# Gate steps, attention scores and softmax ahead of the last key product, eleven weight places, row products in one piece, a split last slot

## The chip, the cores and the metric

The kernel runs on all 8 cores of one Trainium2 chip, each with its own 64 rows of the output and the whole set of weights. There is no traffic between cores. The time is that of the slowest core, in microseconds (us) of device time. "Faster" and "slower" compare it with the kernel before.

## What is computed

One transformer block in float32 on 512 frames of width 1024, with 16 meta tokens in front. Cut to what matters:

```python
a = rmsnorm(h, norm_mix_pre)
q_a, k_a, v_a, q_r, k_r, v_r, g_r, gate_a, gate_r = split(a @ w_in)
# A: attention over the own chunk of 64, the chunk before and the meta tokens, with a sink per head
o_a = softmax([q_a @ k_a.T * scale, sink]) @ v_a
# B: retention, 4 heads of 256, over all earlier frames; q_r, k_r are rotated
o_r = (q_r @ k_r.T * decay) @ v_r
o_r = silu(g_r) * o_r * rsqrt(mean(o_r ** 2) + EPS)
h = h + rmsnorm((sigmoid(gate_a) * o_a + sigmoid(gate_r) * o_r) @ w_out, norm_mix_post)
f = square(relu(rmsnorm(h, norm_ffn_pre) @ w_up)) @ w_down
out = h + rmsnorm(f, norm_ffn_post)
```

## The kernel before

**The stream.** Each core reads all weights, 66 slots of 1 MB, in the order in which they are used. A slot holds two steps, and a step is a 128 x 1024 piece of a weight matrix (`STEPS`). The kinds are K (keys of a retention head, two steps for each of four heads), qr (retention queries), kv (attention keys and values), qa (attention queries), g (gate of retention), ga and gr (the two merge gates), v, wo (output projection), up and dn (the feed-forward part, 32 steps each). SyncE issues all transfers in one queue (`load`, L350). A slot goes into a place in the on-chip memory. There are `RAW` = 12 places at first, one more from slot 26 (`KEYS_FREE`, in the memory of the split keys), two more from slot 31 (`SCORES_FREE`, in the memory of the rotated keys) and five more from slot 45 (`MIXER_FREE`). Before it issues a slot, SyncE waits until the last steps of the slot that had the place are done (`step_done`, which TensorE raises once per step). At slot 26 it also waits for `k_parts` = 4, that is until VectorE has taken the last key product from the accumulation banks, and issues the decay table first.

**The order of work.** TensorE's instructions are written out by hand. `step_products` does one step, and a table `aux` names what follows a step. The order of steps before is K0, four qr, K1, four qr, K2, kv, qa, K3, then g, ga, v, gr, wo, up, dn. The products of K and kv are split in three: the weight is cut in a high part (`w_hi`, ScalarE, L459) and a low part (`w_lo`, VectorE, L671), both in a place of their own or in the slot's place. ScalarE and VectorE have tables `aux` too, and run them behind the splits for the same step. A split for a step is made as far ahead as the two places of `w_hi` allow (`splits_ahead`): that of K3's first step stands in ScalarE's order at the last kv step, before `take_kv` (L508, L509), which takes keys and values for the turns at L934.

**Attention.** `turn_qa` (behind the first K3 step), `attention_scores` (L956, behind the fourth g step), then on VectorE `softmax_mask` (L722) and `softmax_max`, and on ScalarE `exps` (L528).

**Retention.** `ret_scores` (L969) needs all four rotated key heads (GpSimd's `rotate_k`, behind VectorE's `k_products`). `weaken` (L756, VectorE) multiplies the scores by the decay table, `turn_scores` (L978) turns them, `p_hi_part` (ScalarE, L566) and `p_lo_part` (VectorE, L762, L766) split them, and `ret_rows` (L990 to L999) multiplies them with the input rows, one call for each of five tiles of rows. Before, `ret_scores` stands behind the last g step, `turn_scores` behind the second ga step, and the five `ret_rows` behind ga steps 5, 6, 7 and 8 (the last two together). The v steps (L1161) multiply the result by the v weights.

**The end.** `by_side` does a group of steps with a tail: for the last `BY_SIDE` steps all products of the left 256 columns come first, then all of the right, so that the closing sums of the left can start. For dn the tail is 2 steps, which are the two of the last slot. Behind them stand the squares (ScalarE, L596), the sum over the two halves (TensorE, L1033), the power (GpSimd, L446), the closing operation in two halves (VectorE, L908) and two stores (L380).

**The start.** `first` holds the identity, the turned meta rows and the norm columns; `rows` holds the 512 input rows of the core in four tiles, of which tile 0 has its own rows. The first rows are turned by TensorE (L1080) as soon as they have landed.

Of the kernel before, what the change touches and what calls it, by code (L numbers as in the profile page):

```python
# [13 lines left out]
P = 128  # L14
D = 1024
# [18 lines left out]
RAW = 12  # L34
HI = 2
STEP = 1024

# [14 lines left out]
BY_SIDE = {"gr": 6, "wo": 4, "dn": 2}  # L52
# [27 lines left out]
KEYS_FREE, SCORES_FREE, MIXER_FREE = AT["g", 0, 0] // 2 + RAW, AT["ga", 0, 0] // 2 + RAW + 1, AT["wo", 0, 0] // 2 + RAW + 3  # L80
# [9 lines left out]
def hybrid_block(nc, small, w_first, x_rows, meta_rows, post_in, weights, cos_sin_in, decay_in, mask_in, out):  # L90
    ctx = ExitStack()
    with ctx:
# [15 lines left out]
        first = keep("first", [P, P + KT * META + 2 * KT])  # L108
        ident = first[:, 0:P]
        xm32 = first[:, P:P + KT * META].rearrange("p (f c) -> p f c", f=KT)  # L110
        cols = first[:, P + KT * META:].rearrange("p (n f) -> p n f", n=2)
# [10 lines left out]
        neg_half = keep("neg_half", [P, 2])  # L122
# [50 lines left out]
        m_in = m_buf("m_in", [META, D])  # L173

# [22 lines left out]
        prob = l_buf("prob", [P, UNITS, KEYS])  # L197
        soft = l_buf("soft", [P, 6, UNITS])
# [12 lines left out]
        first_landed, hi_ready, lo_ready, step_done = sem("first_landed"), sem("hi_ready"), sem("lo_ready"), sem("step_done")  # L211
        raw_landed = [sem(f"raw_landed{i}") for i in range(N_PLACES)]
        rows_landed = [sem(f"rows_landed{i}") for i in range(4)]
        small_landed, turned, first_hi = sem("small_landed"), sem("turned"), sem("first_hi")
# [53 lines left out]
        def arrival(s):  # L268

            place = SLOT_PLACE[s // 2]  # L270
            return (first_landed, 16) if s == 0 else (raw_landed[place], 16 * SLOT_PLACE[:s // 2 + 1].count(place))
# [12 lines left out]
        def xw32(i):  # L284
            return x_flat[:, D * i:D * (i + 1)].rearrange("p (f c) -> p f c", f=KT)

# [53 lines left out]
        def _(sp):  # L340
# [11 lines left out]
            def load_rows(i):  # L352
                sp.dma_start(rows[:, i, :], x_rows[i]).then_inc(rows_landed[i], 16)
# [18 lines left out]
            for slot in range(RAW, N_SLOTS):  # L372
# [12 lines left out]
        def _(pool):  # L385
# [11 lines left out]
            def make_constants():  # L397
                pool.wait_ge(small_landed, 16)
# [44 lines left out]
            nc.gpsimd.tensor_tensor(head_rs, head_rs, neg_half[:], ALU.pow).then_inc(head_pow, 1)  # L443
# [6 lines left out]
        def _(act):  # L450
# [26 lines left out]
            def first_weights(a):  # L477
                act.wait_ge(*arrival(0))
# [21 lines left out]
            def first_squares():  # L500
                act.wait_ge(xw_lo_ready, 4)
                squares(0, rows[:, 0, :], P, 0)
# [8 lines left out]
            def own_rows():  # L511
                for half in range(2):
                    last = nc.scalar.activation(x_own[half * Q:half * Q + Q, :], rows[OWN, 0, half * COLS:(half + 1) * COLS], ACT.Copy)
# [19 lines left out]
            def rows_hi(i):  # L533
                if i == 0:
                    act.wait_ge(step_done, AT["K", 3, 1] + 1)
                nc.scalar.activation(r_hi[:, i, :], rows[:, i, :], ACT.Copy).then_inc(r_hi_ready, 1)
# [75 lines left out]
            act.wait_ge(small_landed, 16)  # L612
# [15 lines left out]
            for i in range(2, 4):  # L628
# [6 lines left out]
                ("kv", 0, 3): [take_kv, own_rows] + [lambda i=i: squares(i + 1, rows[:, i, :], P, i) for i in range(1, 4)], ("K", 3, 0): [take_v_meta, take_qt],  # L635
# [738 lines left out]
```

## Time and profile before

| | |
|---|---|
| median of 3 runs | 236.24 us (235.94 to 237.16) |
| the profiled execution | 235.98 us, span of its slowest core (core 2) 234.5 us |
| spans of cores 0 to 7 | 233.3, 234.3, 234.5, 229.1, 234.0, 232.2, 233.7, 231.3 us |
| TensorE, VectorE, ScalarE, GpSimd busy | 90%, 31%, 24%, 12% of the span |
| moved | 73.19 MB, mean 312 GB/s |
| weight slots, issue to landing | median 20.4 us for 52 slots of `raw` |

The engines are PE (TensorE matmul), PEld (its weight load), DVE (VectorE), ACT (ScalarE), POOL (GpSimd) and SP (SyncE, which issues all transfers). A q behind a name is the engine's own queue of instructions. All rows are of core 2 unless another core is named. One float32 product is two rows of TensorE's matmuls.

### The profile page before, as it was taken

How to read it: one execution, taken by the hardware profiler on the slowest of the kernel's cores; microseconds unless marked ns; L12 is line 12 of the kernel's file. 1: busy time of each engine (PE TensorE's matmuls, PEld its weight loads, DVE VectorE, ACT ScalarE, POOL GpSimd, SP SyncE). 2: the span in 40 equal slices, each digit the busy share in tenths (PEclk: the TensorE clock that was granted, in tenths of full speed). 3: DMA queues.
4: the chain of work that ended last, by engine and by line, in shares of the span. 5: the costliest groups of instructions: out<-in, count | busy, mean ns of one | idle time of the engine just before them, and what ended most of it. 6: DMA issues, size and time to landing. Idle time of an engine off the chain costs nothing.

```text
span 234.5 us, 3868 instructions; the slowest of 8 cores (229.1 to 234.5 us)
## 1 busy us (share of the span) xinstructions
PE 211.7 (90%) x1482; PEld 138.2 (59%) x1482; DVE 73.1 (31%) x117; ACT 56.8 (24%) x114; POOL 28.0 (12%) x43
## 2 busy tenths in 40 slices
PE   5469999999999999999999999999999999856671
PEld 1359959969864399353878775643333266544340
DVE  0196363073293020987402023124221121000003
ACT  2373172121147421695003221211110110000000
POOL 1010046060360500700000001000000000000000
PEclk9997999999999999999999999999999999999997
DMA  4999999999999996599999999999999999999931
GB/s 92 296 332 331 334 356 338 335 340 338 348 342 358 302 328 217 174 298 303 345 338 352 342 344 351 335 345 351 352 323 365 335 321 299 356 333 351 376 162 45
DMA packets 11142, 73.19 MB, mean 312 GB/s; under 512 B 1250, under 2 KB 1762, under 8 KB 2804
## 3 DMA queue, kind: packets, MB, share of 16 engines
q1 hardware_dynamic: 11124, 72.94, 92.0%
q8 instruction: 12, 0.20, 0.4%
q14 instruction: 6, 0.05, 0.1%
HBM read 72.68 MB, written 0.26 MB: 311 GB/s over the span
## 4 chain that ended last, share of the span: by engine, by line
PE 72%; DMA 17%; SPq 5%; DVE 2%; ACT 2%; issue 1%; POOLq 0%; DVEq 0%; ACTq 0%
PE ps L1172 22%; PE ps L1073 20%; DMA raw_late<-in_weights 14%; PE ps L1191 7%; SPq L350 4%; DMA rows<-in_x_rows 3%; PE ps L1161 3%; PE ps L1080 2%; PE ps L990 2%; PE ps L991 2%; PE ps L992 2%; PE ps L969 2%; PE ps L1152 1%; PE ps L1155 1%; PE ps L923 1%
## 5 line engine op out<-in xcount | busy, mean ns | idle before, releaser
L1191 PE MATMUL ps<-raw,ut 128*64 128x256 f32 x192 | 22.8, 382 | 8.0 <-DMA raw<-in_weights 8.0
L1172 PE MATMUL ps<-raw,xo 128*64 128x512 f32 x128 | 30.1, 601 | 0.0
L1191 PEld LDWEIGHTS ps<-raw,ut 128*64 128x64 f32 x192 | 14.7, 137 | 16.2 <-issue 12.0
L671 DVE TENSOR_TENSOR w_lo<-raw,w_hi 128x1024 fp32r<-128x1024 f32 x12 | 17.3, 1453 | 13.5 <-ACT w_hi L459 13.5
L1073 PE MATMUL ps<-xw_hi,w_hi 128*128 128x264 f32 x128 | 18.9, 300 | 1.9 <-ACT w_hi L480 1.7
L1073 PEld LDWEIGHTS ps<-xw_hi,w_hi 128*128 128x128 f32 x128 | 17.0, 197 | 5.0 <-issue 5.0
L1073 PE MATMUL ps<-xw_lo,w_hi 128*128 128x264 f32 x128 | 17.0, 285 | 0.0
L1073 PE MATMUL ps<-xw_hi,w_lo 128*128 128x264 f32 x128 | 16.9, 285 | 0.0
L459 ACT ACTIVATE w_hi<-raw 128x1024 fp32r<-128x1024 f32 x11 | 11.5, 1056 | 20.5 <-PE ps L1073 16.1
L1172 PE MATMUL ps<-raw,fx 128*64 128x512 f32 x72 | 16.4, 596 | 0.0
L1172 PEld LDWEIGHTS ps<-raw,xo 128*64 128x64 f32 x128 | 8.2, 136 | 13.7 <-issue 12.7
L1073 PEld LDWEIGHTS ps<-xw_hi,w_lo 128*128 128x128 f32 x128 | 16.2, 188 | 0.0
L1073 PEld LDWEIGHTS ps<-xw_lo,w_hi 128*128 128x128 f32 x128 | 16.1, 188 | 0.0
L708 DVE TENSOR_TENSOR krot<-ps,cos_sin 128x528 f32<-128x528 f32 x8 | 5.6, 702 | 24.3 <-PE ps L1073 24.3
L446 POOL TENSOR_TENSOR stat<-stat,neg_half 128x1 f32<-128x1 f32 x3 | 1.6, 541 | 88.3 <-DVE stat L808 88.3
L900 DVE TENSOR_TENSOR y<-ps,post 128x256 f32<-128x256 f32 x1 | 0.4, 425 | 34.6 <-ACT u_nat L596 34.6
L413 POOL TENSOR_TENSOR krot<-krot,k_part 128x528 f32<-128x528 f32 x4 | 5.3, 1318 | 47.7 <-DVE k_part L710 47.7
L1172 PEld LDWEIGHTS ps<-raw,fx 128*64 128x64 f32 x72 | 4.9, 136 | 8.9 <-issue 8.7
L596 ACT ACTIVATE u_nat<-ps 128x256 f32<-128x256 f32 x2 | 0.8, 385 | 38.4 <-PE ps L1191 38.4
L990 PE MATMUL ps<-p_hi,r_hi 128*128 128x256 f32 x32 | 9.4, 293 | 0.0
L415 POOL TENSOR_TENSOR krot<-krot,k_part 128x528 f32<-128x528 f32 x4 | 9.2, 2304 | 0.0
L1172 PE MATMUL ps<-raw_late,fx 128*64 128x512 f32 x40 | 9.2, 597 | 0.0
(188 smaller groups left out, 289.5 us busy)
## 6 DMA issues: line engine op xcount, KB each, us to landing
raw<-in_weights SPq DMA_DIRECT2D x52, 1024.0 KB, 20.4
raw_late<-in_weights SPq DMA_DIRECT2D x6, 1024.0 KB, 21.8
raw_krot<-in_weights SPq DMA_DIRECT2D x4, 1024.0 KB, 25.0
raw_hi<-in_weights SPq DMA_DIRECT2D x3, 1024.0 KB, 12.4
rows<-in_x_rows SPq DMA_DIRECT2D x4, 512.0 KB, 9.7
raw<-in_w_first SPq DMA_DIRECT2D x2, 512.0 KB, 10.2
cos_sin<-in_cos_sin SPq DMA_DIRECT2D x1, 528.0 KB, 12.5
decay<-in_decay SPq DMA_DIRECT2D x1, 528.0 KB, 7.5
```

The lines of the kernel that those rows point to most:

```text
L350: sp.dma_start(raw_slot(slot).rearrange("p a c -> p (a c)"), weights[slot]).then_inc(raw_landed[SLOT_PLACE[slot]], 16)
L413: nc.gpsimd.tensor_tensor(krot[:, 2 * hd, :], krot[:, 2 * hd, :], k_part[:, 0], ALU.subtract)
L415: nc.gpsimd.tensor_tensor(krot[:, 2 * hd + 1, :], krot[:, 2 * hd + 1, :], k_part[:, 1], ALU.add).then_inc(krot_ready, 1)
L459: nc.scalar.activation(hi_of(s), raw_of(s), ACT.Copy).then_inc(hi_ready, 1)
L671: nc.vector.tensor_tensor(lo_of(s), raw_of(s), f32(hi_of(s)), ALU.subtract).then_inc(lo_ready, 1)
L708: nc.vector.tensor_tensor(krot[:, 2 * hd + e].rearrange("p (a c) -> p a c", a=2), key_ps[0], cos_sin[:, e].rearrange("p (a c) -> p a c", a ...
L969: last = mm(ps[u * Q:u * Q + Q, 4 + n, 0:HALF], qrot[:, f, :], krot[:, f, c * HALF:(c + 1) * HALF], start=e == 0, stop=e == 1)
L990: mm(pa_ps(f), r_hi[:, t, x], p_hi[:, t, :], start=t == 0 and f % 2 == 0, stop=False, skip_group_check=True)
L1073: last = mm(key_ps[part][:, n, :], wk[:, k * P:(k + 1) * P], x[:, k, n * HALF:(n + 1) * HALF], start=n_pass == 0 and k == 0, stop=n_pass = ...
L1161: last = mm(dst, pa[:, part, 2 * s_half + u, :], w[:, s_half * COLS + u * 256:s_half * COLS + u * 256 + 256], start=part == 0 and u == 0, ...
L1172: last = mm(bank(g)[half * Q:half * Q + Q], x[:, part, :], w[:, half * COLS:(half + 1) * COLS], start=s == FIRST[g], stop=s == LAST[g])
L1191: last = mm(dst[half * Q:half * Q + Q], x[:, part, :], w[:, at:at + 2 * P], start=s == FIRST[kind, idx], stop=s == LAST[kind, idx])
```

## The change

- Steps: the eight g steps come ahead of K3, in TensorE's order and in the stream. K3 is now slot 17 instead of 13.
- `turn_qa` follows the first g step, and `attention_scores` still the fourth; since the g steps are ahead of K3, so are the scores, the mask and the softmax. The scores use the banks that the K products use, so K3 waits for `masked` and the scores only for three heads of `k_parts`.
- `ret_scores` goes behind the fifth ga step, `turn_scores` behind the seventh, all five `ret_rows` behind the eighth.
- `RAW` is 11. The memory goes to `prob` and `soft`, which are now live while the split inputs still are. The later places come from slots 29, 34 and 44.
- `first` and tile 0 of the rows arrive in one transfer, `head` (5,184 bytes a partition); the first weight step arrives in two.
- The last slot arrives in three transfers: its first step, then the left and the right columns of its last step, each with a semaphore. The tail of dn is one step. The closing operation and the store are in one piece.

```diff
-RAW = 12
+RAW = 11
...
-                         ("qa", 0, range(KT)), ("K", 3, range(2)), ("g", 0, range(KT)), ("ga", 0, range(KT)), ("v", 0, range(KT)), ("gr", 0, range(KT))):
+                         ("qa", 0, range(KT)), ("g", 0, range(KT)), ("K", 3, range(2)), ("ga", 0, range(KT)), ("v", 0, range(KT)), ("gr", 0, range(KT))):
...
-BY_SIDE = {"gr": 6, "wo": 4, "dn": 2}
+BY_SIDE = {"gr": 6, "wo": 4, "dn": 1}
...
-KEYS_FREE, SCORES_FREE, MIXER_FREE = AT["g", 0, 0] // 2 + RAW, AT["ga", 0, 0] // 2 + RAW + 1, AT["wo", 0, 0] // 2 + RAW + 3
+KEYS_FREE, SCORES_FREE, MIXER_FREE = AT["ga", 0, 0] // 2 + RAW, AT["v", 0, 0] // 2 + RAW + 1, AT["wo", 0, 0] // 2 + RAW + 3
...
             sp.dma_start(post_src[:], post_in).then_inc(post_landed, 16)
-            sp.dma_start(first[:], small).then_inc(small_landed, 16)
-            load_rows(0)
+            sp.dma_start(head[:], head_in).then_inc(rows_landed[0], 16)
             load_rows(1)
-            sp.dma_start(raw[:, 0, 0, :], w_first[0]).then_inc(first_landed, 16)
+            for a in range(2):
+                sp.dma_start(raw[:, 0, 0, 512 * a:512 * a + 512], w_first[0][:, 512 * a:512 * a + 512]).then_inc(first_landed[a], 16)
...
-            for c in range(2):
-                sp.wait_ge(o_ready, c + 1)
-                sp.dma_start(out[:, 256 * c:256 * c + 256], y[:, 256 * c:256 * c + 256]).then_inc(stored, 16)
-            sp.wait_ge(stored, 16 * 2)
+            slot = N_SLOTS - 1
+            sp.wait_ge(step_done, 2 * SLOT_TENANT[slot] + 2)
+            sp.dma_start(raw_slot(slot)[:, 0, :], weights[slot][:, 0:STEP]).then_inc(raw_landed[SLOT_PLACE[slot]], 16)
+            for side in range(2):
+                sp.dma_start(raw_slot(slot)[:, 1, :].rearrange("p (h c) -> p h c", h=2)[:, :, SIDES[side]],
+                             weights[slot][:, STEP:].rearrange("p (h c) -> p h c", h=2)[:, :, SIDES[side]]).then_inc(last_landed[side], 16)
+            sp.wait_ge(o_ready, 1)
+            sp.dma_start(out, y[:]).then_inc(stored, 16)
+            sp.wait_ge(stored, 16)
...
             def attention_scores():
-                pe.wait_ge(k_parts, RH)
+                pe.wait_ge(k_parts, RH - 1)
...
             def ret_scores():
                 pe.wait_ge(krot_ready, RH)
                 pe.wait_ge(qrot_ready, 1)
-                pe.wait_ge(masked, 1)
+                pe.wait_ge(k_parts, RH)
...
                     if part == 0:
                         pe.wait_ge(k_parts, idx)
+                    if part == 0 and idx == 3:
+                        pe.wait_ge(masked, 1)
...
+                if s == N_STEPS - 1:
+                    pe.wait_ge(last_landed[side], 16)
```

**TensorE from the meta values to the row products.** Before, with K3 as the six rows of L1073 (L918 is `turn_qa`, L956 the attention scores, L969 the retention scores, L978 their turning, L990 the first row product):

```order
L940 MATMUL ps<-kv_m,const 16x256
L1172 MATMUL ps<-raw,xo 64x512 x8
L1073 MATMUL ps<-xw_hi,w_hi 128x264 x16
...
L918 MATMUL ps<-first,q_nat 128x128 x4
...
L1172 MATMUL ps<-raw,xo 64x512 x8
L956 MATMUL ps<-kt,qt 64x144 x16
L1172 MATMUL ps<-raw,xo 64x512 x8
L969 MATMUL ps<-krot,qrot 64x264 x16
L1172 MATMUL ps<-raw,xo 64x512 x4
L978 MATMUL ps<-first,p_sb 128x128 x8
...
L1172 MATMUL ps<-raw,xo 64x512 x6
```

The changed kernel, the same stretch (the lines are 13 or 11 further down; L1084 is K3):

```order
L1185 MATMUL ps<-raw,xo 64x512 x10
L929 MATMUL ps<-head,q_nat 128x128 x4
L1185 MATMUL ps<-raw,xo 64x512 x6
L967 MATMUL ps<-kt,qt 64x144 x16
L1185 MATMUL ps<-raw,xo 64x512 x8
L1084 MATMUL ps<-xw_hi,w_hi 128x264 x16
...
L1185 MATMUL ps<-raw,xo 64x512 x10
L980 MATMUL ps<-krot,qrot 64x264 x16
L1185 MATMUL ps<-raw,xo 64x512 x4
L989 MATMUL ps<-head,p_sb 128x128 x8
...
L1185 MATMUL ps<-raw,xo 64x512 x2
```

A step is two products (x2). K3 moved behind all eight g steps and the attention scores; one ga step (x2) instead of three (x6) now stands between the turning and the row products, and none inside them.

**SyncE, the weight slots up to the decay table.** Before (L371 is the mask, L376 decay; the first row of L350 ends at slot 11, the second at slot 25):

```order
L371 DMA late_in<-in_mask 128x152
L350 DMA raw<-in_weights 128x2048 x14
L376 DMA decay<-in_decay 128x1056
L350 DMA raw_hi<-in_weights 128x2048
L350 DMA raw<-in_weights 128x2048 x4
```

The changed kernel:

```order
L379 DMA late_in<-in_mask 128x152
L358 DMA raw<-in_weights 128x2048 x18
L384 DMA decay<-in_decay 128x1056
L358 DMA raw_hi<-in_weights 128x2048
L358 DMA raw<-in_weights 128x2048 x4
```

Decay, and the wait for K3's last product with it, is now behind slot 28 (11 + 18 slots) instead of slot 25.

## Rows read from the trace of the kernel before

**Rows 1.** Windows: us; busy us of PE, PEld, DVE, ACT, POOL; PEclk; DMA share; GB/s.

```profile
3.00:4.00 1.00, 1.00 (x2) 0.48 (x3) 0.03 (x1) 0.00 (x0) 0.00 (x0) 1.00 0.59 134
...
90.00:96.00 6.00, 6.00 (x42) 4.35 (x43) 2.11 (x4) 2.25 (x3) 0.64 (x1) 1.00 0.24 97
96.00:102.00 6.00, 6.00 (x56) 2.43 (x54) 5.77 (x8) 3.71 (x4) 4.07 (x4) 1.00 0.92 287
...
188.00:229.00 41.00, 31.83 (x267) 20.08 (x265) 2.34 (x4) 1.20 (x4) 0.00 (x0) 1.00 0.90 311
```

**Rows 2.** Chain that ended last, in order of time: start us, us, what.

```profile
93.65 3.58 PE ps L1172 x16
97.23 1.14 PE ps L956 x32
...
107.23 1.24 PE ps L978 x10
...
194.53 32.26 DMA raw_late<-in_weights
...
226.92 1.96 PE ps L1191 x16
```

**Rows 3.** Line L350, single issues: duration ns, start us; issue to landing us.

```profile
L350 SPq DMA_DIRECT2D raw<-in_weights x1: 327/327/327, 50.1 to 50.1; - x1
...
DMA to landing us min/median/max: 21.8/21.8/21.8
...
L350 SPq DMA_DIRECT2D raw<-in_weights x1: 328/328/328, 81.4 to 81.4; - x1
...
DMA to landing us min/median/max: 12.1/12.1/12.1
...
L350 SPq DMA_DIRECT2D raw<-in_weights x1: 328/328/328, 93.7 to 93.7; - x1
...
DMA to landing us min/median/max: 7.3/7.3/7.3
...
L350 SPq DMA_DIRECT2D raw<-in_weights x1: 328/328/328, 129.8 to 129.8; - x1
...
DMA to landing us min/median/max: 11.3/11.3/11.3
```

**Rows 4.** Timeline of ScalarE around 70 us: start us, us, instruction [idle before].

```profile
70.07 1.06 ACT L459 ACTIVATE w_hi<-raw 128x1024 fp32r<-128x1024 f32 x1 [1.86 <-PE ps L1155]
72.36 0.69 ACT L508 ACTIVATE kv_nat<-ps,stat 128x512 f32<-128x512 f32 x1 [1.23 <-PE ps L1155]
72.95 0.67 ACT L509 ACTIVATE kv_m<-ps,stat 48x512 f32<-48x512 f32 x1
```

**Rows 5.** Line L350 on core 6, single issues, as in rows 3.

```profile
L350 SPq DMA_DIRECT2D raw<-in_weights x1: 328/328/328, 47.8 to 47.8; - x1
...
DMA to landing us min/median/max: 24.7/24.7/24.7
...
L350 SPq DMA_DIRECT2D raw<-in_weights x1: 328/328/328, 91.4 to 91.4; - x1
...
DMA to landing us min/median/max: 6.2/6.2/6.2
...
L350 SPq DMA_DIRECT2D raw<-in_weights x1: 328/328/328, 127.5 to 127.5; - x1
...
DMA to landing us min/median/max: 12.4/12.4/12.4
```

**Rows 6.** Timeline of TensorE on core 6, the first turn of the keys.

```profile
71.79 0.33 PE L934 MATMUL ps<-first,kv_nat 128*128 128x128 f32 x1
```

**Rows 7.** Line L350 on core 0, the issue at 91.5 us.

```profile
DMA to landing us min/median/max: 4.7/4.7/4.7
```

**Rows 8.** Timeline of VectorE: the first decay products, the last low part.

```profile
104.25 1.11 DVE L756 TENSOR_TENSOR p_sb<-ps,decay 128x264 f32<-128x264 f32 x3 [0.52 <-DMA decay<-in_decay]
...
110.18 0.47 DVE L766 SCALAR_TENSOR_TENSOR p_pack<-ps,stat,p_pack 16x256 fp32r<-16x256 f32 x1 [0.23 <-ACT p_pack L570]
```

More of the change, by code:

```diff
@@ L87, with hybrid_block @@
 STAT_COL = {"recent": 0, "old": 1, "meta": 4}
-def hybrid_block(nc, small, w_first, x_rows, meta_rows, post_in, weights, cos_sin_in, decay_in, mask_in, out):
+def hybrid_block(nc, head_in, w_first, x_rows, meta_rows, post_in, weights, cos_sin_in, decay_in, mask_in, out):
     ctx = ExitStack()
@@ L121, in hybrid_block @@
         row_ms, row_rs = stat[:, 32:37], stat[:, 37:40]
-        neg_half = keep("neg_half", [P, 2])
+        neg_half = keep("neg_half", [P, 8])
+        with ExitStack() as arriving:
+            head = arriving.enter_context(nc.sbuf_tensor("head", [P, HEAD + D], F32))
+        first = keep("first", [P, HEAD])
+        ident = head[:, 0:P]
+        xm32 = head[:, P:P + KT * META].rearrange("p (f c) -> p f c", f=KT)
+        cols = head[:, P + KT * META:HEAD].rearrange("p (n f) -> p n f", n=2)
         mixer = ExitStack()
@@ L270, in arrival @@
             place = SLOT_PLACE[s // 2]
-            return (first_landed, 16) if s == 0 else (raw_landed[place], 16 * SLOT_PLACE[:s // 2 + 1].count(place))
+            return (raw_landed[place], 16 * SLOT_PLACE[:s // 2 + 1].count(place))
         def split_count(s):
@@ L285, in xw32, with row_tile @@
             return x_flat[:, D * i:D * (i + 1)].rearrange("p (f c) -> p f c", f=KT)
+        def row_tile(i):
+            return rows[:, i, :] if i else head[:, HEAD:]
         def turned_ps(i):
@@ L371, in _ @@
             sp.dma_start(late_in[:], mask_in).then_inc(late_landed, 16)
-            for slot in range(RAW, N_SLOTS):
+            for slot in range(RAW, N_SLOTS - 1):
                 if slot == KEYS_FREE:
@@ L501, in first_squares @@
                 act.wait_ge(xw_lo_ready, 4)
-                squares(0, rows[:, 0, :], P, 0)
+                squares(0, head[:, HEAD:], P, 0)
                 squares(1, m_in[:], META, 4)
@@ L512, in own_rows @@
                 for half in range(2):
-                    last = nc.scalar.activation(x_own[half * Q:half * Q + Q, :], rows[OWN, 0, half * COLS:(half + 1) * COLS], ACT.Copy)
+                    last = nc.scalar.activation(x_own[half * Q:half * Q + Q, :], head[OWN, HEAD + half * COLS:HEAD + (half + 1) * COLS], ACT.Copy)
                 last.then_inc(x_own_ready, 1)
@@ L905, in _ @@
             dve.wait_ge(y_ready, 4)
-            for c in range(2):
-                half = slice(256 * c, 256 * c + 256)
-                nc.vector.scalar_tensor_tensor(out=y[:, half], in0=y[:, half], scalar=row_rs[:, 2:3], in1=h[:, half], op0=ALU.mult, op1=ALU.add).then_inc(o_ready, 1)
+            nc.vector.scalar_tensor_tensor(out=y[:], in0=y[:], scalar=row_rs[:, 2:3], in1=h[:], op0=ALU.mult, op1=ALU.add).then_inc(o_ready, 1)
         @block.tensor
@@ L1079, in turn_rows @@
                 for f in range(KT):
-                    last = nc.tensor.transpose(turned_ps(i)[:, f, :], rows[:, i, f * P:(f + 1) * P], ident)
+                    last = nc.tensor.transpose(turned_ps(i)[:, f, :], row_tile(i)[:, f * P:(f + 1) * P], ident)
                     if f % 4 == 3:
@@ L1354 @@
     sinks = np.repeat(np.asarray(attn_sinks)[0].reshape(2, UNITS), Q, axis=0)
+    small = np.concatenate([np.eye(P, dtype=np.float32), turned(np.asarray(meta_tokens)), norm_cols], axis=1)
     shared = {
-        "small": np.ascontiguousarray(np.concatenate([np.eye(P, dtype=np.float32), turned(np.asarray(meta_tokens)), norm_cols], axis=1)),
         "meta_rows": np.ascontiguousarray(meta_tokens),
@@ L1368 @@
         rows[2 * Q + OLD - n_old:] = frames[0:n_old]
-        given = {**shared, "x_rows": rows.reshape(4, P, D), **tables(core, sinks)}
+        given = {**shared, "head": np.ascontiguousarray(np.concatenate([small, rows[0:P]], axis=1)), "x_rows": np.ascontiguousarray(rows[P:].reshape(3, P, D)), **tables(core, sinks)}
         maps.append({f"in_{n}": a for n, a in given.items()})
```

50 lines of the change are left out of this document (24 added, 26 removed).

## The prediction

> **What bounds the kernel now.** I read the windows first, then the chain of waits, then the issues of the weight slots one by one. A slot is 1 MB and holds two steps; I number slots in the order of the stream, 0 to 65. TensorE is busy nearly everywhere, yet the end is not its own: in the last 41 us it works 31.83 us, so about 9.2 us of it is waiting [rows 1]. The chain says for what. The last slot is issued at 194.53, lands 32.26 us later, and behind it stand only 1.96 us of products and the closing steps [rows 2]. So the transfers set the end, and the question is where they stood still. They did so once: in 90 to 96 us their share is 0.24 at 97 GB/s, and the next window moves 287 [rows 1]. The issues show why. Slot 24 is issued at 81.4 and lands 12.1 us later, at 93.5; slot 25 waits for the last key product K3, whose end at 93.65 frees its place. It is issued at 93.7 and lands 7.3 us later, at 101.0, where a full queue would have landed it at about 96.6 [rows 3]. With slots landing every 3.06 us ((226.8 - 141.1) / 28, from slot 37 to slot 65 [rows 2, 3]) that is over 4 us lost. A slot of 1.05 MB every 3.06 us is 343 GB/s, so the 287 cost some more while the flow builds up again. All that is lost in transfers comes back at the end one for one, as long as TensorE has its 9.2 us to spare.
>
> So an edit counts by two things: whether a slot's place comes free in time, and what stands behind the last landing.
>
> **The edits, one by one.** (a) *K3 behind the gate steps.* TensorE's work up to the end of K3 grows by eight gate steps and the attention scores. Four gate steps take 3.58 us, so eight take 7.16; the scores take 1.14 [rows 2]. K3 then ends at 93.65 + 8.3 = 101.95 on core 2. The two scores and the softmax cost the path nothing more: between scores and K3 stand four gate steps (3.6 us), the same cover that the mask on VectorE had before. If that cover is too short, K3 starts later by the difference.
>
> (b) *K3's weights come four slots later in the stream, but ScalarE's split copy of them still stands ahead of its two copies of keys and values.* This is a wait that no row of before shows, as the weights had landed by then. Now they are in slot 17. Its landing is read from the slot that stood in that rank: issued 50.1, landed 21.8 us later, 71.9 [rows 3]. The split copy then runs from 72.0 for 1.06 us instead of from 70.07, and the two copies follow in 1.26 us (72.36 to 73.62) and end at 74.4 [rows 4]. On core 2 TensorE asked for them at about 74.1, so it waits 0.4 us. On core 6 the same slot lands at 47.8 + 24.7 = 72.5, the copies end at 74.9, and TensorE wants them at 71.79: 3.1 us [rows 5, 6]. Bounds: 0 (landed early) to 3.5. K3's end is then 102.35 on core 2 and 91.4 + 8.3 + 3.1 = 102.8 on core 6 [rows 5].
>
> (c) *Eleven places.* A place is now freed by the slot eleven earlier. Up to slot 27 the queue stays full or within half a microsecond of it: slots 24 to 27 wait for gate steps, which are done by 102 - 12 = 90 us (K3 takes the 12 up to 93.65, since slot 24 was freed by the step ahead of it at 81.4). Slot 28 waits for K3. The queue runs dry at about 93.5 + 3 x 3.06 = 102.7 and slot 28 is issued at 102.4, so there is a hole, but only of the time that a restart takes (4.7 us on core 0, 6.2 on core 6, 7.3 on core 2 from issue to landing [rows 3, 5, 7]) less one slot's 3.06: 1.6 to 4.2 us, in place of the over 4 us of before. Alone this would gain some 2 us.
>
> (d) *Row products in one piece.* Before, six gate-A steps stand between the turning of the scores and the end of the row products; each pair frees a slot on the way. Now one stands there, and the products of all five tiles follow with no slot freed. I price TensorE's way from the end of K3 to the end of the second value step, which frees slot 36's place. Before, the turning starts at 107.2 and the slot behind the two value steps is issued at 129.8 [rows 2, 3], 22.6 us; less six gate-A steps (5.6 us, by 3.58 for four and a little more inside the row products) leaves 17.0. Two waits appear. The decay table is issued only when K3's last product is taken, and the weakening of the scores began at 104.25, with VectorE idle for the table, 10.6 us after K3's end [rows 8]. That was hidden; now TensorE reaches the turning at about K3 + 10.7, and it can start only after four such operations (three took 1.11 us), at K3 + 12.1: 1.4 us. And the small parts of the scores that the row products need come 3.5 us after the turning starts (107.2 to 110.18 + 0.47 [rows 8]); 1.24 us of turning and a single gate-A step cover 2.1 of them: 1.4 us more. So value step 2 ends at K3 + 12.1 + 17.0 + 3.5 - 1.24 = K3 + 31.3 us; with both waits hidden it would be 27.8 (129.8 - 93.65 less 8.3). I take 31.3 and 31.0 for core 6, whose decay came a little sooner.
>
> Slot 36 is thus issued at 133.65 on core 2 and 133.8 on core 6. The queue has only slots up to 35: from slot 28 at 108 on, seven slots and the half-size decay table at 3.1 us each land the last at about 131.5. It is dry, and a second hole opens: slot 36 lands a restart later, 6.0 us on core 2 (between its own 7.3 and core 0's 4.7) and 6.2 on core 6, and slot 37 another 3.1 us: 142.8 and 143.1. Before, slot 37 landed at 129.8 + 11.3 = 141.1 and at 127.5 + 12.4 = 139.9 [rows 3, 5]. So the flow is **late** by 1.7 us on core 2 and 3.2 on core 6. Behind that the frees come about as fast as the slots land, and (c) no longer matters, since this hole swallows it. The shift reaches the end whole. TensorE's own lateness there, 133.6 - 129.8 = 3.8 us, fits into its 9.2.
>
> (e) *The end.* Of 1.96 us of products behind the last landing (16 rows, two steps of both sides) [rows 2], 4 rows remain, 0.5 us: 1.46 gained. Against it the last two pieces go in runs of 1 KB. The nearest row is the start, where the input with 1,088-byte runs moves: 134 GB/s at a share of 0.59, or 227 GB/s for full engines [rows 1]. By it 0.5 MB takes 2.3 instead of 1.5 us, 0.8 lost; by no difference at all, 0. I take 0.3. One store of 256 KB in place of two, and one closing operation in place of two, I cost at 0.1 gained, bounds 0.3 either way. Together -1.2, from -1.7 to -0.4. The Trainium skill (DMA: Bandwidth & Descriptors, Specifications) sets the least transfer for line rate at 512 B. By that rule the 1 KB pieces cost nothing and this term would be -1.5.
>
> (f) *The head.* Identity, meta rows and the first rows come in one transfer, the first weights in two. The start waits for the first rows; the small input no longer precedes them, but what was made from it (ScalarE's and VectorE's small copies) now starts with them and is covered by the first four turns. I take 0, from -0.5 to +0.3. What it gained for TensorE would be lost again at the wait of (b), which is tied to a landing.
>
> **Sum.** The profiled execution took 235.98 us with core 2 at 234.5 and core 6 at 233.7. Core 2: 234.5 + 1.7 - 1.2 = 235.0. Core 6: 233.7 + 3.2 - 1.2 = 235.7, now the slowest. That is 1.2 us above the old slowest span; against the median of the runs shown, 236.24, **237.4**, of which I take off 0.1 for the head: **237.3 us**.
>
> **The rivals.** *The covers hold (faster).* K3's weights land in time, the decay table comes with slot 28 in its first half, and TensorE is at value step 2 by 101.95 + 27.8 = 129.75. With a restart of 4.7 us slot 37 lands at 137.6 instead of 141.1, -3.5; with the end's -1.5 the time is 231.3, and with half of it 234. For: on core 2 the wait of (b) is only 0.4 us, and a transfer that starts well can be 2.6 us quicker than on core 2. Against: core 6's landing of slot 17's rank, and the wait for decay, which stands in a row already.
>
> *A quick restart.* My price of a lone slot, 6.0 to 6.2 us, may be too high on the slow cores: core 0 shows 4.7 [rows 7]. At 4.7 everywhere the sum falls by 1.5, to 235.8. The Trainium skill (DMA: Bandwidth & Descriptors, Anatomy of one DMA) fits a transfer as about 2.0 us plus bytes over 436 GB/s, for the queue that GpSimd drives. By that, an estimate, 1 MB alone would take 4.4 us; core 0's row agrees nearly, core 2's 7.3 does not.
>
> *Two slow recoveries (slower).* After the hole of before the next window moved 287 GB/s [rows 1], not 343: 6 x (1 - 287 / 343) = 1.0 us. Now there are two holes, and the second is the one that counts; if it restarts at core 2's 7.3 us on all cores (+1.1) and recovers as slowly (+1.0), the time is 239.4. It decides from the point where slot 36 is issued after slot 35 has landed, about 131.5 us. If the issue comes before 127, this rival is dead.
>
> *The change does not do what it says*: the hole is not removed but moved behind the row products. That is my forecast's own mechanism.
>
> **Chances.** The forecast, 236.2 to 238.6: 0.50, split evenly by the line between the same and slower. Covers hold: 0.20, nearly all faster. Quick restart: 0.12, nearly all within. Slow recoveries: 0.18, slower. Faster by over 0.5% (about what a measurement of this kernel can tell from no change) 0.22; within 0.35; slower 0.43. The range that should hold the time 8 times in 10 goes from 234.0, the middle of the first rival, to 239.8, past the last.
>
> **What would show it.** Right: the windows show a low transfer share near 102 to 106 us and again near 131 to 137, and full between 91 and 97; TensorE waits ahead of the turned keys at about 74, ahead of the turned scores with VectorE waiting for decay, and ahead of the row products; 4 matmul rows stand behind the last landing. Wrong: slot 36 issued while slots are still queued, or no second low window. Then the end comes earlier by what this hole was priced at. If TensorE waits for weights before 190 us, the place count is short elsewhere and all of this is too low.

## The result, and the profile after

| | before | after |
|---|---|---|
| median, beside each other | 236.09 us | 242.58 us |
| ratio | | 1.021 (1.016 to 1.026) |
| the profiled execution | 235.98 us | 241.81 us |
| its slowest span | 234.5 us (core 2) | 240.3 us (core 1) |

The changed kernel is slower by 2.1% (1.6 to 2.6). By that ratio its time is about 241 us; I had forecast slower with 0.43, but 237.3 us and at most 239.8.

The median is that of four executions (239.55, 241.81, 243.35 and 253.70 us); some executions, here and below, are slow, most of them because neighbouring cores have a mean granted clock of 0.87 to 0.92, so ratios go by the fast ones (here 241.81 and 239.55) and mean spans by the cores that kept the clock.

The list of spans is the first thing to read, for it already splits the cores in two kinds:

```profile
core 0: 238.0 us, clock 0.978
core 1: 240.3 us, clock 0.983
core 2: 235.4 us, clock 0.994
core 3: 239.6 us, clock 0.983
core 4: 237.3 us, clock 0.979
core 5: 235.2 us, clock 0.987
core 6: 239.3 us, clock 0.982
core 7: 238.7 us, clock 0.983
```

Cores 2 and 5 end near the forecast (235.0 for core 2), the six others 2 to 5 us later. For core 2 that is luck, as its own paragraph on the prediction shows below. What parts the two kinds lies at 72 to 84 us. On core 1, the answer to [rows 4] and [rows 6] (timeline: start us, us, engine, line, instruction, idle before it and what ended that):

```profile
72.26 1.06 ACT L472 ACTIVATE w_hi<-raw 128x1024 fp32r<-128x1024 f32 x1 [6.53 <-DMA raw<-in_weights]
...
73.79 0.67 ACT L522 ACTIVATE kv_m<-ps,stat 48x512 f32<-48x512 f32 x1
74.61 0.30 PE L945 MATMUL ps<-head,kv_nat 128*128 128x128 f32 x1 [2.89 <-ACT kv_m L522]
76.20 3.68 PE L1185 MATMUL ps<-raw,xo 128*64 128x512 f32 x8
```

The first three rows, with one left out, are the wait that the prediction describes: ScalarE is idle for 6.53 us until K3's weights have landed, splits them, and only then takes the keys and values that TensorE has been waiting for since 71.7. The last row is what the prediction lacks. Eight matmul rows took 3.68 us; in [rows 2] sixteen took 3.58. The windows show the reason (us; busy us of PE, PEld, DVE, ACT, POOL; PEclk; DMA share; GB/s):

```profile
72.00:74.00 2.00, 0.00 (x0) 0.00 (x0) 0.58 (x1) 1.74 (x3) 0.00 (x0) 1.00 0.95 340
...
76.00:78.00 2.00, 2.00 (x8) 0.73 (x9) 0.54 (x2) 1.85 (x3) 0.77 (x2) 0.50 0.93 360
78.00:80.00 2.00, 2.00 (x7) 0.32 (x4) 0.00 (x0) 1.37 (x4) 1.40 (x6) 0.50 0.34 143
80.00:82.00 2.00, 2.00 (x6) 0.51 (x6) 0.00 (x0) 0.00 (x0) 0.80 (x3) 0.54 0.43 70
```

Behind the wait the granted clock is 0.50, which is 1.2 GHz of the 2.4, up to about 82 us. PE counts as busy for all of it, so neither its busy time nor the list of waits tells. The DMA share falls at 78 to 82, as the places that the qa steps free come free late, by the wait and by the slow steps. Core 2, whose wait was 0.82 us, has no such stretch:

```profile
76.00:78.00 2.00, 2.00 (x10) 0.63 (x10) 0.00 (x0) 1.49 (x4) 1.40 (x6) 1.00 1.07 311
```

The waits are 2.93, 2.89, 0.82, 2.68, 2.21, 1.51, 3.25 and 3.35 us on cores 0 to 7. The clock stayed at 1.00 on cores 2 and 5 alone.

The two holes, the answer to [rows 1], on core 1:

```profile
102.00:108.00 6.00, 6.00 (x43) 4.60 (x44) 1.71 (x3) 1.86 (x2) 0.25 (x1) 1.00 0.64 232
...
130.00:140.00 10.00, 9.63 (x85) 7.90 (x86) 1.66 (x4) 2.11 (x5) 0.00 (x0) 1.00 0.76 265
```

Ahead of the first the share is 1.02 (96 to 102 us), between them 1.00 (114 to 130). They are where the prediction has them, but the second is not quite the one that it describes. The prediction has slot 36 issued 2 us after slot 35 has landed. On cores 2 and 5 slot 36 was issued 0.8 to 1.1 us after that landing, on cores 0 and 3 about with it, and on cores 1, 4, 6 and 7 ahead of it, by 0.6 to 1.4 us (on core 1 at 135.8 us, with slot 35 landing at 136.9). The queue was down to its last slot there and not dry, so the hole is spread more thinly. Single issues of the weight slots on core 1, the answer to [rows 3], the slot behind K3 and the one behind value step 2:

```profile
L358 SPq DMA_DIRECT2D raw<-in_weights x1: 328/328/328, 106.1 to 106.1; - x1
...
DMA to landing us min/median/max: 5.7/5.7/5.7
...
L358 SPq DMA_DIRECT2D raw<-in_weights x1: 328/328/328, 135.8 to 135.8; - x1
...
DMA to landing us min/median/max: 6.4/6.4/6.4
```

The stretch from K3 to the row products, the answer to [rows 8] (same columns as the timeline above):

```profile
111.67 3.78 PE L980 MATMUL ps<-krot,qrot 128*64 128x264 f32 x32 [1.19 <-POOL krot L428]
...
120.84 0.36 PE L1001 MATMUL ps<-p_hi,r_hi 128*128 128x256 f32 x1 [1.42 <-DVE p_pack L779]
```

There are two waits, but one is another than I named: TensorE waits 1.19 us ahead of the retention scores for GpSimd's last rotated keys, and not ahead of their turning for the decay table. That wait for the keys came first and hid the other. The wait for the small parts is 1.42 us, as priced.

And the end, the chain of core 1 (start us, us, what) beside [rows 2]:

```profile
198.14 32.66 DMA raw_late<-in_weights
230.94 3.26 PE ps L1206 x28
```

This is slot 64. The three transfers of slot 65 land at 231.9, 232.6 and 233.3 us, and the products end 0.9 us behind the last of them.

### The profile page after: what moved, and what is told of

Its sections match the earlier page's. It is cut to its first block, busy times and chain, and to the rows that moved or that the text cites. A ratio compares the mean times of both kernels' runs of the same rounds, so it can differ in the third digit from the quotient of the medians.

```text
span 240.3 us, 3871 instructions; the slowest of 8 cores (235.2 to 240.3 us)
## 1 busy us (share of the span) xinstructions
PE 214.2 (89%) x1482; PEld 139.5 (58%) x1482; DVE 71.8 (30%) x116; ACT 56.5 (24%) x114; POOL 28.0 (12%) x43
## 4 chain that ended last, share of the span: by engine, by line
PE 57%; DMA 22%; SPq 12%; issue 3%; ACT 2%; DVE 1%; POOL 1%; POOLq 0%; ACTq 0%; DVEq 0%
PE ps L1084 21%; DMA raw_late<-in_weights 14%; SPq L358 11%; PE ps L1185 11%; PE ps L1206 7%; DMA raw<-in_weights 5%; DMA rows<-in_x_rows 3%; PE ps L1174 3%; PE ps L1001 2%; PE ps L1002 2%; PE ps L1003 2%; PE ps L980 2%; PE ps L1091 1%; POOL krot L428 1%; PE ps L934 1%
## 5 line engine op out<-in xcount | busy, mean ns | idle before, releaser
L1185 PE MATMUL ps<-raw,xo 128*64 128x512 f32 x128 | 31.9, 637 | 0.0
L1206 PE MATMUL ps<-raw,ut 128*64 128x256 f32 x160 | 19.1, 382 | 5.4 <-DMA raw<-in_weights 5.4
L1084 PE MATMUL ps<-xw_hi,w_hi 128*128 128x264 f32 x128 | 19.2, 306 | 1.4 <-ACT w_hi L493 1.4
L1084 PEld LDWEIGHTS ps<-xw_hi,w_hi 128*128 128x128 f32 x128 | 17.7, 205 | 4.3 <-issue 4.2
L1206 PEld LDWEIGHTS ps<-raw,ut 128*64 128x64 f32 x160 | 12.1, 137 | 12.2 <-issue 8.6
L1185 PEld LDWEIGHTS ps<-raw,xo 128*64 128x64 f32 x128 | 8.9, 145 | 15.9 <-issue 15.4
L1084 PE MATMUL ps<-xw_lo,w_hi 128*128 128x264 f32 x128 | 17.0, 285 | 0.0
L1084 PE MATMUL ps<-xw_hi,w_lo 128*128 128x264 f32 x128 | 16.9, 284 | 0.0
L1084 PEld LDWEIGHTS ps<-xw_hi,w_lo 128*128 128x128 f32 x128 | 16.2, 188 | 0.0
L1084 PEld LDWEIGHTS ps<-xw_lo,w_hi 128*128 128x128 f32 x128 | 16.2, 188 | 0.0
L1185 PE MATMUL ps<-raw,fx 128*64 128x512 f32 x64 | 14.8, 598 | 0.0
L1002 PE MATMUL ps<-p_lo,r_hi 128*128 128x256 f32 x32 | 9.0, 281 | 0.0
L1003 PE MATMUL ps<-p_hi,rows_low 128*128 128x256 f32 x32 | 9.0, 281 | 0.0
```

Source lines behind the costliest of these rows:

```text
L1002: mm(pa_ps(f), r_hi[:, t, x], p_lo[:, t, :], start=False, stop=False, skip_group_check=True)
L1003: last = mm(pa_ps(f), rows_low[:, t, x], p_hi[:, t, :], start=False, stop=False, skip_group_check=True)
L1084: last = mm(key_ps[part][:, n, :], wk[:, k * P:(k + 1) * P], x[:, k, n * HALF:(n + 1) * HALF], start=n_pass == 0 and k == 0, stop=n_pass = ...
L1185: last = mm(bank(g)[half * Q:half * Q + Q], x[:, part, :], w[:, half * COLS:(half + 1) * COLS], start=s == FIRST[g], stop=s == LAST[g])
L1206: last = mm(dst[half * Q:half * Q + Q], x[:, part, :], w[:, at:at + 2 * P], start=s == FIRST[kind, idx], stop=s == LAST[kind, idx])
```

## The experiments

Theory A: the wait at the keys costs its length and the half clock behind it, and both reach the end through K3; beside it the changed kernel has one weight place too few. Rival B: this wait does nothing, as K3 and the row products are bound by transfers; the loss is from one piece or from the new start and end.

**The changed kernel again** (`e0_after`), as the base of the next ones.

> The changed kernel once more, beside the three below. Theory A (TensorE's wait for keys and values, and the half clock behind it, make the second hole in the transfers deeper): about 1.02 of before, again cores whose wait is over 2 us at clock 0.5 for some us behind it, and these the late ones. Rival B (the late state is one of transfers that are slower as such): cores late without a longer wait.

Mean span 238.3 us, that of the kernel before on the same chip 232.6: 5.7 us. In its profile the waits at the keys are 1.83 to 4.03 us, and the granted clock fell behind them on all eight cores, which cost 1.7 us on three of them and 2.6 to 3.2 on five. None was late without such a wait.

**Keys and values ahead of the split of K3** (`e1_keys_first`). ScalarE takes them before it waits for slot 17 (long lines are cut at their ends in this and the next excerpts):

```diff
             for s, step in enumerate(STEPS[:AT["wo", 0, 0]]):
+                if step == ("kv", 0, 3):
+                    take_kv()
                 split_until(splits_ahead(s))
...
-("kv", 0, 3): [take_kv, own_rows] +
+("kv", 0, 3): [own_rows] +
```

> The changed kernel with one edit: ScalarE takes keys and values ahead of the split copy of K3's first step. Theory A: TensorE's idle time before the first turn of the keys falls from 2.9 us to under 0.9, the clock stays 1.00 there, K3 ends some 5 us sooner on the late cores (101 instead of 106 us), the second hole moves with it, and the time is 235.5 to 237.5, ratio 0.995 to 1.005. Rival B (the place count and the row products in one piece cost it whatever happens at the keys): K3 sooner, but slot 36 hardly so, ratio 1.015 to 1.02.

238.76 us, ratio 1.008 (1.005 to 1.012); mean span 234.2 us. So 4.1 us of the 5.7 are gone. The time is still above the expected 235.5 to 237.5: the other 1.6 us belong to the rest of the change. The same place on core 1, where the split of K3 now follows at 72.60 and nobody waits for it:

```profile
71.73 0.67 ACT L522 ACTIVATE kv_m<-ps,stat 48x512 f32<-48x512 f32 x1
72.85 0.33 PE L947 MATMUL ps<-head,kv_nat 128*128 128x128 f32 x1
```

Both holes stay (windows, same columns as above):

```profile
102.00:108.00 6.00, 4.82 (x30) 1.99 (x28) 3.28 (x5) 3.74 (x5) 4.70 (x4) 1.00 0.70 260
...
130.00:140.00 10.00, 10.00 (x138) 7.70 (x136) 0.61 (x2) 2.18 (x3) 0.00 (x0) 1.00 0.79 241
```

Rival B falls. From the issue that the last kv step frees to the one that K3 frees, this kernel takes 28.25 us on most cores (28.2 to 28.8 on all). The changed kernel takes 29.1 and 29.8 on cores 2 and 5, and 32.8 to 34.5 on the others. What is over 28.25 less the core's wait is 0.04 and 0.06 us on cores 2 and 5, 1.6 on core 0, and 2.9 to 3.2 on cores 1, 3, 4, 6 and 7. That is what the low clock costs.

**The wait kept, TensorE busy in it** (`e5_busy_wait`): 26 transposes of the identity into a free bank ahead of the wait.

```diff
             def turn_keys():
+                pe.wait_ge(q_parts, 1)
+                for _ in range(26):
+                    nc.tensor.transpose(turn_ps[:, 0:P], ident, ident)
                 pe.wait_ge(kv_ready, 1)
```

> The changed kernel with 26 transposes of the identity, about 3 us at full clock, ahead of the wait for keys and values; they compute nothing that is used. It tells the wait from the clock. Theory A, clock part: TensorE is idle for under 1 us in place of 2.9, the granted clock stays 1.00 behind it, the turns start at the same time as in the changed kernel, and K3 ends about 2.4 us sooner; ratio about 1.01. Rival C (the wait alone costs, the clock is only a sign): K3 ends as late as in the changed kernel, ratio 1.02.

Mean span 236.5 us, 1.8 less than `e0_after`. The same two issues lie 31.3 us apart on average, 2.5 less than in `e0_after` (2.4 was expected; rival C had none). On core 1 the transposes fill the gap, and the clock stays, as it does on all eight cores:

```profile
71.88 3.06 PE L944 MATMUL ps<-head 128*128 128x128 f32 x26
```

```profile
76.00:78.00 2.00, 2.00 (x10) 0.47 (x10) 0.53 (x2) 1.71 (x5) 1.04 (x4) 1.00 0.95 365
```

Work that computes nothing made the kernel faster. Of the 4.1 us that the wait cost, 1.8 were the clock, and the rest the delay itself.

**The wait alone, in the kernel before** (`e10_before_wait_short`, `e11_before_wait_long`). TensorE has 0.45 us of slack at this place on every core of the kernel before. ScalarE repeats its copy two and five times, so nothing but the wait is new:

```diff
                 act.wait_ge(step_done, LAST[g] + 1)
+                for i in range(2):
+                    nc.scalar.activation(kv_nat[:], bank(g), ACT.Copy, scale=rstd[:, 0:1]).then_inc(spent, 1)
+                    act.wait_ge(spent, i + 1)
```

> The kernel before with two more ScalarE copies of the values ahead of the copy that TensorE waits for. TensorE had 0.45 us of slack there on every core, the copies take 0.7 to 0.9 us each, so it waits about 1.1 us at the turns of the keys. Theory (a wait of this length leaves the granted clock at 1.00, a longer one halves it): clock 1.00 at 74 to 84 us, K3 ends 1.1 us later, slot 25 is issued 1.1 us later, and the time is 0.5 to 1.1 us longer, ratio 1.002 to 1.005. Rival (the wait is absorbed ahead of K3 or at the end): ratio 1.000. Rival (any wait there costs clock): over 2 us, ratio 1.009.

> The same with five more copies: TensorE waits 3.0 to 3.9 us, the length it waits in the changed kernel. Theory: the granted clock is 0.50 for about 5 us behind the wait, which costs 1.5 to 2.7 us beside it; K3 ends 5 to 6 us later, the hole behind slot 24 grows by that, and the time is 4.5 to 6 us longer, ratio 1.019 to 1.025. Rival (the wait alone counts): 3.0 to 3.9 us, ratio 1.013 to 1.016, with the clock at 1.00. Rival (TensorE's slack at the end takes it): under 1.005.

Short: 237.70 us, ratio 1.009 (1.007 to 1.012). Long: 242.39 us, ratio 1.030 (1.027 to 1.033). Both cost more than I expected. The short one took the time of the rival by which any wait there costs clock, and on three of eight cores it did. The short wait is the same on all cores, 1.19 us, but not what follows. Core 0 and core 1 in turn, first the wait, then the window around it, then the two issues that stand before and behind K3:

```profile
72.84 0.30 PE L938 MATMUL ps<-first,kv_nat 128*128 128x128 f32 x1 [1.19 <-ACT kv_m L513]
...
72.00:86.00 14.00, 13.16 (x68) 7.06 (x69) 1.68 (x2) 7.29 (x13) 2.96 (x9) 0.88 0.99 315
...
71.74 0.33 SPq L351 DMA_DIRECT2D raw<-in_weights  x1
94.07 0.33 SPq L351 DMA_DIRECT2D raw<-in_weights  x1
```

```profile
72.62 0.30 PE L938 MATMUL ps<-first,kv_nat 128*128 128x128 f32 x1 [1.19 <-ACT kv_m L513]
...
72.00:86.00 14.00, 13.38 (x83) 8.78 (x84) 1.68 (x2) 7.07 (x12) 2.94 (x9) 1.00 1.00 328
...
71.52 0.33 SPq L351 DMA_DIRECT2D raw<-in_weights  x1
92.26 0.33 SPq L351 DMA_DIRECT2D raw<-in_weights  x1
```

The two issues lie 22.33 us apart on core 0 and 20.74 on core 1; in the kernel before they lie 19.5 apart on every core. The wait accounts for 1.24, the clock for another 1.6. Cores 5 and 7 did as core 0 did, the other five as core 1. So the clock can fall behind a wait of 1.19 us, and whether it does differs from core to core in one execution. The long wait is 3.53 us, and the clock fell on all eight:

```profile
75.50 0.30 PE L938 MATMUL ps<-first,kv_nat 128*128 128x128 f32 x1 [3.53 <-ACT kv_m L513]
...
72.00:86.00 14.00, 10.50 (x34) 3.56 (x35) 0.46 (x1) 7.80 (x14) 2.94 (x9) 0.76 0.83 295
...
72.05 0.33 SPq L351 DMA_DIRECT2D raw<-in_weights  x1
98.26 0.33 SPq L351 DMA_DIRECT2D raw<-in_weights  x1
```

On core 1 the two issues are 26.21 us apart, 6.7 over before: 3.6 of wait and 3.1 of clock. Over the cores the clock cost 1.6 twice and 2.7 to 3.1 six times. The mean distance of the two issues grew by 1.8 and 6.2 us in the two kernels, and the mean span by 2.1 (234.6 against 232.5) and 6.2 us (238.7). A delay ahead of K3 reaches the end one for one, and the slack of TensorE near the end takes none of it.

The length of a wait does not tell whether the clock falls. Between 200 and 228 us the kernel before has waits of up to 1.9 us for its weights, with the clock at 1.00. In `e2_before_end` (below) four waits there are over 2 us: behind one of 2.04 us the clock fell to 0.54 (core 4, at 218 us), behind those of 2.02, 2.28 and 2.33 us it stayed at 1.00. The one of 2.28 us, on core 6, with the window behind it:

```profile
220.39 1.95 PE L1197 MATMUL ps<-raw,ut 128*64 128x256 f32 x16 [2.28 <-DMA raw<-in_weights]
...
220.00:222.00 2.00, 1.61 (x16) 1.26 (x16) 0.00 (x0) 0.00 (x0) 0.00 (x0) 1.00 0.93 295
```

What else it takes stays open.

**The parts of the change alone, in the kernel before.** The end (`e2_before_end`: last slot in three transfers, tail of one step, one closing operation, one store), eleven places (`e3_before_raw11`), row products in one piece (`e6_before_one_piece`), and the last two together (`e7_raw11_one_piece`):

```diff
-RAW = 12
+RAW = 11
```

```diff
-                ("ga", 0, 4): [lambda: ret_rows(0)], ("ga", 0, 5): [lambda: ret_rows(1)], ("ga", 0, 6): [lambda: ret_rows(2)],
-                ("ga", 0, 7): [lambda: ret_rows(3), lambda: ret_rows(4)],
+                ("ga", 0, 7): [lambda: ret_rows(0), lambda: ret_rows(1), lambda: ret_rows(2), lambda: ret_rows(3), lambda: ret_rows(4)],
```

> The kernel before with the end edits alone (last slot in three transfers, a tail of one step, one closing operation, one store). By the prediction's term: 1.2 us less (0.4 to 1.7), ratio 0.995, and 4 matmul rows in place of 16 behind the last landing. Rival: the 1 KB pieces land so much later that nothing is left, ratio 1.000.

> The kernel before with 11 places in place of 12 and nothing else. Theory A (holes open where a place is freed too late): slot 24 now waits for K3 in place of slot 25, so the one hole is a slot (3.1 us) deeper, and spans grow by about 3 us, ratio 1.013. Rival E (a place more or less is hidden, since the hole is ended by K3 and not by the number of places): 1.000 to 1.003.

> The kernel before with the five row products in one piece behind the last gate-A step. Theory A: slot 37 is issued at the same time as before, since the same work stands ahead of value step 2, and was queued 5.8 us deeper than a restart needs, so no second hole opens: ratio 1.000, at most 1.002. Rival F (the piece as such starves the queue): a second low window near 130 us and ratio over 1.01.

> Both edits: 11 places and the row products in one piece, in the order of before. Theory A: like the 11 places alone (ratio 1.013), because the flow is then late enough that slot 36, freed at about 130 us, still meets a full queue. Rival G (the two together are what opens the second hole, whatever the order of K3): 1.02 or more, with a low window near 130 us.

| kernel | ratio | mean span against 233.3 us |
|---|---|---|
| end | 0.998 (0.995 to 1.002) | -0.6 |
| eleven places | 1.013 (1.008 to 1.018) | +3.0 |
| one piece | 1.000 (0.996 to 1.003) | +0.1 |
| both of the last | 1.016 (1.011 to 1.020) | +3.7 |

The two middle ones came as expected. Both together cost 0.6 us more than the two alone; no low window opens near 130 us (share 1.01 at 126 to 132 us on core 3), so rival G is out. For the end the interval holds both the expected 0.995 and its rival, 1.000.

A place costs one slot's time, 3.0 us against the 3.06 of the prediction: with K3 in its old position the queue holds one slot less to move while K3 runs. The windows of `e3_before_raw11`, on core 4:

```profile
84.00:90.00 6.00, 6.00 (x51) 6.00 (x51) 0.00 (x0) 0.60 (x1) 0.00 (x0) 1.00 0.76 273
90.00:96.00 6.00, 6.00 (x58) 3.33 (x60) 4.13 (x6) 3.90 (x4) 2.66 (x2) 1.00 0.34 123
```

The hole now begins ahead of 90 us, and is added to the one of the kernel before, which has shares of 0.99 and 0.62 in these windows on core 4. One piece costs nothing there, since the queue was full at 126 to 132 us (share 1.01 on core 6 of `e6_before_one_piece`).

The chain of `e2_before_end` shows why the end gains little:

```profile
225.40 3.26 PE ps L1197 x28
...
228.79 0.33 ACT u_nat L602
229.17 0.39 ACT u_nat L602
...
231.59 0.75 DVE y L912
```

The products end at 228.66 and the closing operation at 232.34, 3.7 us later; in the kernel before it was 228.88 to 232.28, 3.4 us. With a tail of one step the squares of the left half are no longer done when the right half's products end, and both stand on the chain. And the store of 256 KB lands in 2.0 us where the last of 128 KB took 1.7. That gives 0.6 us back.

**Half of the gate steps ahead of K3** (`e4_mid`, `e8_mid_again`, `e9_mid_raw11`). Four of the eight g steps go ahead of K3 and four stay behind it. Scores and softmax stay behind K3, so twelve places fit. The retention scores and their turning stand two ga steps later than before, and the row products behind ga steps 6, 7 and 8. It has the new end.

```diff
-("K", 3, range(2)), ("g", 0, range(KT)),
+("g", 0, range(4)), ("K", 3, range(2)), ("g", 0, range(4, KT)),
...
-KEYS_FREE, SCORES_FREE, MIXER_FREE = AT["g", 0, 0] // 2 + RAW,
+KEYS_FREE, SCORES_FREE, MIXER_FREE = AT["g", 0, 4] // 2 + RAW,
```

> The kernel before with its twelve places and the split last slot, and with K3 between the fourth and the fifth gate step; attention scores behind the last gate step, retention scores behind gate-A step 2, their turning behind step 4, row products behind steps 6, 7 and 8. Theory A (holes open where a place is freed too late): slot 27 waits for K3 (97.3 us) with the queue at 99.6, so the first hole nearly closes (restart 5.5 against 3.1 us of a slot, minus the 2.3 us still queued), and with 12 places and some of the row products spread the second stays under 1 us: 4 to 5 us gained there and 1.2 at the end, 230 to 232 us, ratio 0.975 to 0.985. Rival D (a hole moves but does not close, since the work between frees is the same): 234 to 236, ratio 0.993 to 1.0, of which the end gives 1.

Mean span 230.1 us against 232.6. The same kernel again, and its form for eleven places:

> The kernel of e4_mid again, since most of its executions had a pair of cores at a lower granted clock. Theory A (twelve places keep the queue full and K3 between gate steps four and five closes the hole): the cores that kept the clock spanned 230.1 us on average against 232.6 for the kernel before, so 233.5 us here, ratio 0.989 (0.983 to 0.996). Rival (this order itself makes the chip lower the clock, because TensorE never rests): the kernel falls to the lower clock in more executions than the kernel before does on the same chip, and the time is at or above 236 us.

> e4_mid with eleven weight places in place of twelve. Theory A (the places are what the order of K3 stands or falls by): one place costs here what it did in the old order, 3.0 us of span, so 236.5 us, 1.002 of the kernel before (0.995 to 1.008), and the hole behind the last key product is back. Rival (the place only mattered where K3 ends late in relation to it): under 1 us over e8_mid_again, ratio 0.993 or less.

`e8_mid_again`: 232.98 us, ratio 0.990 (0.987 to 0.992), **faster than both kernels**: its mean span is 2.2 us under that of the kernel before, that of `e0_after` was 5.7 over it. That is short of the 4 to 6 us that I had first expected of this order. `e9_mid_raw11`: 236.53 us, ratio 1.004 (1.001 to 1.007), as expected. Mean spans 230.3 and 233.5 us: the place is worth 3.2. The windows on core 6, of `e8_mid_again`, then of `e9_mid_raw11`:

```profile
90.00:96.00 6.00, 6.00 (x50) 5.85 (x51) 0.00 (x0) 0.04 (x1) 0.00 (x0) 1.00 0.99 340
96.00:102.00 6.00, 6.00 (x56) 2.29 (x52) 5.89 (x9) 3.86 (x4) 4.42 (x4) 1.00 0.96 314
```

```profile
90.00:96.00 6.00, 6.00 (x47) 5.19 (x47) 0.83 (x2) 0.98 (x2) 0.00 (x0) 1.00 0.72 239
96.00:102.00 6.00, 5.68 (x54) 2.20 (x52) 5.90 (x10) 3.70 (x5) 4.74 (x4) 1.00 0.70 249
```

In the first no hole is left, in the second one is, with TensorE doing nearly the same work in both. Neither waits at the keys. So moving K3 back, here by half of the way, closes the hole if its weights still land before ScalarE asks for them and the twelfth place stays.

## Why the prediction was wrong, step by step

**(a) Right in its size.** Eight gate steps and the scores were put at 8.3 us. Without the wait the stretch from the last kv step to K3's end grew from 19.5 to 28.25, 8.75.

**(b) The first step that failed.** The prediction says: "On core 6 the same slot lands at 47.8 + 24.7 = 72.5, the copies end at 74.9, and TensorE wants them at 71.79: 3.1 us". The mechanism and the wait were right (3.25 us on core 6), and that only some cores have it. Its price was the wait alone. The granted clock behind it was left out, 2.9 us more on core 6, and with 3.35 us on core 7 a total of 6.3. I had no row for it, since TensorE waits nowhere that long between 20 and 190 us in the kernel before, and I took a stretch of waiting to cost its length. The wait also came on more cores than the one: over 2 us on six of eight, and the time is that of the slowest.

**(c) Half right.** "Alone this would gain some 2 us" was said of eleven places with K3 behind the gate steps. There is no K3 with twelve places in that position to compare, as the memory of the scores and softmax doesn't leave room. Where a place could be compared it was worth 3.0 us (old order) and 3.2 (K3 in the middle), so its price of one slot was at hand and the prediction did not charge it. It argued that the second hole swallows it.

**(d) The second step that failed.** Up to the second hole it was too dear: value step 2 ended 29.7 us behind K3 on cores 1 and 2 and not 31.3. Of the two waits named, the one for the small parts came as priced (1.42 against 1.4), the one for the decay table not at all; 1.19 us of waiting for the rotated keys stood ahead of it. Slot 36 landed 6.4 us after its issue on core 1, 5.6 on core 2 (I took 6.0).

Behind the second hole the prediction let slots land as fast as before ("Behind that the frees come about as fast as the slots land"), and put the recovery at nothing. On average over the cores the seven slots from 37 to 44 took 23.8 us in the changed kernel and 21.5 before, 2.3 more; `e1_keys_first`, on another chip and without the wait, has 23.7. Behind slot 44 the flow was not slower (61.8 us up to slot 64, before 62.4). The pieces of the last slot are not the cause: `e2_before_end`, which has them, took 21.7. Nor was the queue dry. Core 6, first before, then changed:

```profile
142.00:165.00 23.00, 22.87 (x145) 10.44 (x143) 6.76 (x20) 3.53 (x13) 1.08 (x2) 1.00 1.00 345
```

```profile
136.00:142.00 6.00, 6.00 (x73) 4.32 (x70) 0.00 (x0) 1.92 (x2) 0.00 (x0) 1.00 0.75 251
...
142.00:165.00 23.00, 22.87 (x211) 13.19 (x209) 6.92 (x19) 3.94 (x15) 1.49 (x3) 1.00 1.00 325
```

At the same full share less is moved. In this window the four profiled kernels with K3 behind all gate steps move 321 to 327 GB/s on average over the cores, the seven with K3 in its old place 340 to 344. Why a full share moves less there stays open.

**(e) Too large.** -1.2 was forecast; `e2_before_end` has -0.6 in mean spans and -0.4 by the ratio (-1.1 to +0.4). What failed is "One store of 256 KB in place of two, and one closing operation in place of two, I cost at 0.1 gained": with the squares of the left half on the chain it is 0.6 lost.

**(f)** has no run of its own.

**The sum, on core 6.** It was to be 2.0 over its own span before, and was 5.6 (239.3 against 233.7). K3's slot is issued at 105.45 and not at 102.8, +2.65: the clock's 2.9, 0.45 from (a), 0.15 from the wait, and a start that was 0.9 earlier in this execution. Against it value step 2 came 1.2 sooner behind K3. Slot 37, issued at 136.95, landed at 144.85, 1.75 after the forecast's 143.1. The 27 slots from there to slot 64, at 197.47 + 32.37 = 229.84, took 3.15 us each and not the 3.08 of before, 1.9 us over 28 slots; 1.4 of it lies between slots 37 and 44. From slot 64 on it took 239.3 - 229.84 = 9.5 us where one more slot and the old tail took 10.7, so the forecast's -1.2 is there, but behind a later landing. 1.75 + 1.9 is the 3.6 by which core 6 missed.

**Luck on core 2.** Its 235.4 us are close to the forecast's 235.0 by two errors that cancel. Its last kv step freed a place at 71.98 us, 2.2 earlier than in the kernel before (74.22), for which nothing in the forecast stood, and K3 to value step 2 took 1.7 less than forecast. So slot 37 landed at 139.6 and not at 142.8. The 27 slots behind it then took 86.15 us, 3.5 more than at the 3.06 of the prediction.

The rival of **two slow recoveries** (0.18, 239.4 us) had a recovery at 1.0 us, less than half of what it was, with a restart of 7.3 us, which came on no core (5.0 to 6.8), and without the clock. The rival **the covers hold** is ruled out by the wait; **a quick restart** was half right on core 2.

## What to carry to other kernels

A wait of a few microseconds of TensorE can cost twice its length, though not each does, so price it with the granted clock behind it, on every core, and look at PEclk in short windows: busy time and waits don't show it. When a transfer is moved back in a stream, look at what stands behind its first reader in that reader's queue; here two lines in another order on ScalarE were worth 4.1 us. And a buffer less cost one transfer's time, 3.0 and 3.2 us, in both orders where it could be compared. A hole in the transfers can cost more than its own length: here 2.3 us in the seven slots behind it.

## What the hardware showed that was not expected

- At the keys the granted clock fell to 0.50 behind waits of 1.83 to 4.03 us on every core that had one (22 of 22, over the changed kernel, `e0_after` and `e11_before_wait_long`), on three of eight behind one of 1.19 us, and not behind 0.82 and 1.51 us. It cost either 1.6 to 1.7 or 2.6 to 3.2 us of TensorE's time. Near the end of `e2_before_end` it stayed at 1.00 behind 2.28 and 2.33 us.
- 26 transposes in the wait, whose results nobody reads, kept it at 1.00 and took 1.8 us off the mean span.
- With a DMA share of 1.00 at 142 to 165 us, core 6 moved 325 GB/s behind the second hole and 345 in the kernel before.
